# First dilated group by 128-token query tiles and a 256-key window, values copied in blocks of 32 partitions

## Chip, cores, metric

One Trainium2 chip, 8 cores, one program on all of them. The metric is the device time of the slowest core in microseconds (us). Cores 0 to 3 work on one sequence, cores 4 to 7 on the other; each core gets the tokens rolled so that its own 128 rows come first.

## What is computed

Two layers over 512 tokens of width 1024, all in float32. The change is in layer A, a mixer of three dilated window groups over 8 heads of width 128, beside a memory attention (4 heads, 256 memory rows) and a gate:

```
DIL_GROUPS = ((128, 1), (512, 4), (2048, 16))
...
s = einsum(q, k) * E**-0.5                # within a window, per residue of the dilation
s = where(valid, s - slope * distance, -1e30)
p = exp(s - max(s)); l = sum(p)
o = (p / l) @ v;  lse = max + log(l)
...
wts = softmax(lse of the 3 groups);  o = sum(wts * o)
...
y = concat([y_mix, y_mem]) * silu(gate);  x + y @ w_out
```

Group 0 has dilation 1: a query sees keys at a distance of at most 64 tokens. Group 1 has dilation 4 and a distance of at most 64 steps of 4, group 2 dilation 16. Joining the groups by their log-sum-exp is the same as one softmax over the concatenated scores of all groups, and the kernel computes it so.

## The kernel before

**Products.** A float32 product is made from three fp32r matmuls on a high and a low part of each operand (`three`, lines 381 to 383). The parts of the weights are made on the fly: SyncE loads rows of weights into a ring `w_raw`, ScalarE writes `w_hi` (`high`, line 936), VectorE writes `w_lo` as the difference (`low`, line 1241). The q and k columns of a head and group (`("qk", h, g, j)`, j = A11, SUM21, DIFF, CROSS, FALL, A12, A22) are a 2x2 block product in 7 instead of 8 quarter products, for which GpSimd adds quarters of the weights (`sum_weights`, line 641, four `tensor_tensor` of 128x512 for each unit of seven). One product is 4 x 3 matmuls of 128x256. They go in turn to three PSUM banks (0, 1, 7). Within a unit, A11, DIFF, FALL and A22 share one bank, SUM21 and CROSS a second, A12 has the third. ScalarE takes A11, SUM21, DIFF and A22 out of PSUM (line 977), VectorE adds CROSS, FALL and A12 (line 1257); each of these frees the bank for the next product in it. So A22 can't start before VectorE has added FALL.

**Order.** `program_steps` writes the order of the steps out by hand, and every engine walks through the same list. Of each head h come four value steps `("v", h, t)` (24 matmuls of 128x384 each, 128 tokens a step) and three units of seven products. `parts_by_step` gives, for each step, the weight parts that ScalarE and VectorE make "now" and "ahead": ahead up to LOOK = 3072 columns, some six quarters. So the work of step n on VectorE is: its own work, then the low part of a weight needed six products later. The instructions of an engine run in that order. The part `(h, 0, A22)` is made at step A11 of unit 0, `(h, 1, A11)` at SUM21, `(h, 1, SUM21)` at DIFF, `(h, 1, DIFF)` at CROSS, and so on. GpSimd's sums for unit 1 wait until the low part of `(h, 0, A22)` is done (the ring has no room before), those for unit 2 until that of `(h, 1, A22)` is, which is made at A11 of unit 1.

**Attention of head h-1** is put between the steps of head h. The tokens are stored in the order of their residue modulo 4.
- S (one for each residue r, 128 queries): three fp32r matmuls of 128x512 into bank 2 (group 0 against all 512 keys), and two f32 products of 128x128 into bank 3 (groups 1 and 2, line 771; an f32 product is two instructions). S(0) to S(3) stand before v(1), v(2), v(3) and A11 of unit 0.
- VectorE adds bias and takes the minimum (lines 1458 and 1460), joins the two minima (1463); ScalarE takes exp (945) with the sum; VectorE takes the reciprocal (1320) and scales the tile (1322).
- T: six transposes of 128x128 (line 777) into banks 4 and 5, two copies out by ScalarE (1090, 1091). T(0) and T(1) stand in the value steps, T(2) before FALL of unit 0, T(3) before SUM21 of unit 1.
- PV: for group 0 four f32 products of 128x512 (782, eight instructions), for groups 1 and 2 eight of 128x128 (786), before A12 of unit 1. VectorE multiplies the result into y (1479).
- Before S(0), at v(0), the q and k rows of group 0 are split into `qk_hi` by one ScalarE copy of 128x1024 (1038) and `qk_lo` by one VectorE subtraction (1417).
- GpSimd halves the bias tile (line 657, 128x2304) once the last S of a head is through, behind the sums of the head's third unit.

Head 7's attention stands among the gate units 2 and 3 that follow, and then `wout` begins.

Of the kernel before, what the change touches and what calls it, by code (L numbers as in the profile page):

```python
# [28 lines left out]
F32 = mybir.dt.float32  # L29
# [18 lines left out]
NG = 3  # L48
# [32 lines left out]
UNITS = ("gate", "qm", "qk")  # L81

# [3 lines left out]
VW = NG * HD  # L86
# [3 lines left out]
CHUNKED = ("vm", "vmB", "q", "vv", "kk", "qmB", "gc", "wo")  # L90


def program_steps():
# [11 lines left out]
    for h in range(DIL_HEADS):  # L105
        products = [p for g in range(NG) for p in unit("qk", h, g)]
        cuts = [0, 4, 8, 12, 15, 18, 21]
        pieces = [[("v", h, t)] for t in range(NT)] + [products[a:b] for a, b in zip(cuts, cuts[1:])]
        for u, piece in enumerate(pieces):
            if h == 0:  # L110
                if u >= 4 and u % 2 == 0:
                    steps.append(("MPV", (u - 4) // 2))
                if 2 <= u <= 9:
                    steps.append(("MT", u - 2))
                if 1 <= u <= 8:
                    steps.append(("MS", u - 1))
            else:
                steps += [("MPV", MEM_HEADS - 1)] if (h, u) == (1, 0) else []
                steps += {1: [("S", h - 1, 0)], 2: [("S", h - 1, 1)], 3: [("S", h - 1, 2), ("T", h - 1, 0)],
                          4: [("S", h - 1, 3), ("T", h - 1, 1)], 5: [("T", h - 1, 2)], 6: [("T", h - 1, 3)],  # L120
                          7: [("PV", h - 1)]}.get(u, [])
            steps += piece
    h = DIL_HEADS - 1
    late = unit("gate", 2) + unit("gate", 3)
    steps += late[:2] + [("S", h, 0)] + late[2:5] + [("S", h, 1), ("T", h, 0)] + late[5:8] + [("S", h, 2), ("T", h, 1)] + late[8:11]
    steps += [("S", h, 3), ("T", h, 2)] + late[11:] + [("T", h, 3), ("PV", h)]
# [170 lines left out]
def splits_qk(step):  # L297

    if step[0] == "v" and step[1] > 0 and step[2] == 0:
        return step[1] - 1  # L300
    return DIL_HEADS - 1 if step == ("gate", LATE, A11) else None


def later_exp(step):

    return step[2] == NT - 1 and step[1] < DIL_HEADS - 1


# [21 lines left out]
def banks_of(step):  # L330
# [18 lines left out]
    if kind == "yT":  # L349
        return [(0, 1, 7)[step[1]]]  # L350
    if kind == "wo":
        return [2 + step[1]]
    return {"sumx": [6], "summ": [6], "sumx1": [6, 7], "gates": [0, 1], "vm": [0, 1], "vmB": [0, 1], "S": [2, 3], "T": [4, 5],
# [20 lines left out]
def first_of(step):  # L374

    return step[:-1] + (0,)

# [22 lines left out]
def build(nc, A):  # L400
# [8 lines left out]
    with top:  # L409
# [6 lines left out]
        cell = [sb("cell0", [P, 1]), sb("cell1", [P, 1])]  # L416
        small = sb("small", [P, 80])
# [26 lines left out]
        bias = sb("bias", [P, NT * SEQ + 2 * P], stack=layer_a)  # L444
        qk = sb("qk", [P, 2 * NG, SEQ], stack=layer_a)
        recalled = ExitStack()
        kmT = sb("kmT", [P, MEM_HEADS, NMEM], stack=recalled)
        vm = sb("vm", [P, MC, MEM_W], stack=recalled)
        recalled.close()

        qk_hi, qk_lo = (sb(n, [P, 2, SEQ], F32R, stack=layer_a) for n in ("qk_hi", "qk_lo"))
        v = [sb("v0", [P, NT, VW], stack=layer_a), None]
        qm = sb("qm", [P, MEM_HEADS, SEQ], stack=layer_a)
        memory = ExitStack()
        m_hi, m_lo = (sb(n, [P, KC, NMEM], F32R, stack=memory) for n in ("m_hi", "m_lo"))
        memory.close()
        pT0 = sb("pT0", [P, NT, SEQ], stack=layer_a)
        pT12 = sb("pT12", [P, 2, SEQ], stack=layer_a)
        v[1] = sb("v1", [P, NT, VW], stack=layer_a)
        p = [sb(f"p{i}", [P, SEQ + 2 * P], stack=layer_a) for i in range(2)]  # L460
# [35 lines left out]
        def block_y(at, n=1):  # L496
# [14 lines left out]
        m_var, m_tmp = p[0][:, 0:NMEM], p[0][:, NMEM:2 * NMEM]  # L511
# [6 lines left out]
        var_tok, tmp_tok = small[:, 66:70], small[:, 70:74]  # L518

# [14 lines left out]
        (neg_done, exp_done, p_ready, mneg_done, mexp_done, mp_ready, ymem_done, yh_done, yl_done) = (  # L534
            sem("a_" + n) for n in ("neg_done", "exp_done", "p_ready", "mneg_done", "mexp_done", "mp_ready", "ymem_done", "yh_done", "yl_done"))
# [21 lines left out]
        def unit_rows(step):  # L557

            if step[0] == "gate":
                return [y[:, f, :] if f < KC else qm[:, f - KC, :] for f in GATE_UNITS[step[1]]]  # L560
            if step[0] == "qm":
                return [qm[:, 2 * step[1] + i, :] for i in range(2)]
            return [qk[:, 2 * step[2] + i, :] for i in range(2)]
# [9 lines left out]

        def res(a):
# [3 lines left out]
        def nat(a):  # L578
            return a.rearrange("p (i r) -> p i r", r=RES)

# [95 lines left out]
        def _(pe):  # L676
# [39 lines left out]
            for n, step in enumerate(STEPS):  # L716
# [5 lines left out]
                if kind in ("sumx", "summ"):  # L722
# [3 lines left out]
                    for k in range(0, KC, 2):  # L726

                        pe.wait_ge(pair_done, ((0 if kind == "sumx" else KC) + k) // 2 + 1)
                        sq = qk[:, k, 0:w] if k < 6 else pT12[:, k - 6, 0:w]
                        mm = pe.matmul(z[:, 0:w], ones[:], sq, start=(k == 0), stop=(k == KC - 2))  # L730
# [30 lines left out]
                elif kind == "S":  # L761
                    _, hd, r = step
                    if r == 0:
# [4 lines left out]
                    q = slice(r * P, (r + 1) * P)  # L768
                    three(pe, bank[2][:], [a[:, 0, q] for a in (qk_hi, qk_lo)], [a[:, 1, :] for a in (qk_hi, qk_lo)], True, True)
# [951 lines left out]
```

## Time and profile before

| | us |
|---|---|
| runs of the kernel | 947.59, 951.14, 951.66 (median 951.14) |
| profiled execution, its own time | 959.62 |
| its span on the slowest core (core 0) | 957.4 |
| spans of the eight cores | 957.4, 952.5, 952.6, 950.8, 954.0, 943.8, 943.4, 951.1 |
| granted TensorE clock, mean of cores 0 to 3 / 4 to 7 | 0.947 to 0.948 / 0.956 to 0.961 |
| busy on core 0: TensorE, VectorE, ScalarE, GpSimd | 885.6, 593.5, 470.3, 253.9 |

The heads take some 63 us each, from about 183 us (head 0) to 640 us (end of head 7's units); the attention of head 7 ends near 681 us. The profile is of core 0. TensorE's instructions are pipelined: what one costs is the distance from its start to the next one's start, or its share in the chain that ended last, not its duration.

### The profile page before, as it was taken

The page shows a single profiled execution, that of the slowest core. Times are in us where ns is not written, and L with a number is a line of the kernel's source. Part 1 is how long each engine was busy: PE and PEld are TensorE (multiplying, and loading weights), DVE is VectorE, ACT ScalarE, POOL GpSimd, SP SyncE. Part 2 cuts the span into 40 slices and gives each one's busy share as a digit, 9 for nine tenths or more (in the row PEclk, how much of TensorE's full clock was granted, in tenths as well). Part 3 has the DMA queues.
Part 4 walks back from the last instruction along what each step waited for, and adds up shares of the span by engine and source line. Part 5 has one row for each costly group of instructions (what it writes and reads, how often), then busy time and mean ns, then how long its engine had stood idle before and what let it go on. Part 6 is the DMA issues. An engine that isn't in the chain of part 4 may idle for free.

```text
span 957.4 us, 14175 instructions; the slowest of 8 cores (943.4 to 957.4 us)
## 1 busy us (share of the span) xinstructions
PE 885.6 (93%) x5394; PEld 797.4 (83%) x5394; DVE 593.5 (62%) x1029; ACT 470.3 (49%) x926; POOL 253.9 (27%) x151
## 2 busy tenths in 40 slices
PE   2888999999999999999999999998999989999975
PEld 1678979899998998999989999988788776888864
DVE  4977644666557655665576656677663554547865
ACT  4736444555445444463444443645642435445564
POOL 1724022222526416235173252461100100000000
PEclk9989999999999999899998998999989999998889
DMA  9122540141211310412123113122622542215562
GB/s 269 46 89 89 165 143 23 34 144 55 78 67 56 121 46 34 143 56 77 45 78 122 45 63 115 66 78 100 198 88 99 165 143 85 80 55 178 175 184 102
DMA packets 22123, 95.72 MB, mean 100 GB/s; under 512 B 2532, under 2 KB 2548, under 8 KB 21672
## 3 DMA queue, kind: packets, MB, share of 16 engines
q1 hardware_dynamic: 20304, 87.04, 27.0%
q0 software_dynamic: 1664, 7.49, 2.6%
q8 instruction: 44, 0.72, 0.3%
q10 hardware_dynamic: 88, 0.28, 0.1%
q14 instruction: 23, 0.19, 0.1%
HBM read 94.28 MB, written 0.52 MB: 99 GB/s over the span
## 4 chain that ended last, share of the span: by engine, by line
PE 71%; DVE 14%; ACT 6%; issue 5%; DMA 3%; POOL 2%; ACTq 0%; DVEq 0%; POOLq 0%
PE bank L381 20%; PE bank L383 19%; PE bank L382 19%; DVE w_lo L1241 6%; PE bank L782 3%; ACT w_hi L936 3%; POOL w_raw L641 2%; PE bank L777 2%; PE bank L786 1%; DMA b_wg<-in_wg 1%; PE bank L771 1%; DVE qk_lo L1417 1%; ACT p L945 1%; DMA gains<-in_gains 1%; PE bank L864 1%
## 5 line engine op out<-in xcount | busy, mean ns | idle before, releaser
L1241 DVE TENSOR_TENSOR w_lo<-w_raw,w_hi 128x512 fp32r<-128x512 f32 (+1 forms) x396 | 342.2, 893 | 163.2 <-ACT w_hi L936 161.4
L641 POOL TENSOR_TENSOR w_raw<-w_raw 128x512 f32<-128x512 f32 x120 | 189.2, 1587 | 375.3 <-DVE w_lo L1241 248.1
L936 ACT ACTIVATE w_hi<-w_raw 128x512 fp32r<-128x512 f32 (+1 forms) x396 | 239.6, 642 | 89.3 <-POOL w_raw L641 59.4
L381 PE MATMUL bank<-w_hi,h_hi 128*128 128x384 f32 (+1 forms) x392 | 148.3, 378 | 7.3 <-DVE w_lo L1241 4.8
L381 PE MATMUL bank<-t_hi,w_hi 128*128 128x256 f32 x480 | 140.1, 292 | 13.3 <-DVE qk L1257 8.1
L382 PE MATMUL bank<-w_lo,h_hi 128*128 128x384 f32 (+1 forms) x392 | 143.2, 365 | 0.0
L383 PE MATMUL bank<-w_hi,h_lo 128*128 128x384 f32 (+1 forms) x392 | 143.1, 365 | 0.0
L383 PE MATMUL bank<-t_hi,w_lo 128*128 128x256 f32 x480 | 136.6, 285 | 0.0
L382 PE MATMUL bank<-t_lo,w_hi 128*128 128x256 f32 x480 | 136.5, 284 | 0.0
L381 PE MATMUL bank<-h_hi,w_hi 128*128 128x256 f32 (+1 forms) x400 | 122.3, 306 | 15.1 <-DVE h_lo L1306 7.8
L382 PE MATMUL bank<-h_lo,w_hi 128*128 128x256 f32 (+1 forms) x400 | 119.7, 299 | 0.0
L383 PE MATMUL bank<-h_hi,w_lo 128*128 128x256 f32 (+1 forms) x400 | 119.6, 299 | 0.0
L381 PEld LDWEIGHTS bank<-t_hi,w_hi 128*128 128x128 f32 x480 | 92.9, 194 | 16.3 <-DVE qk L1257 9.9
L381 PEld LDWEIGHTS bank<-h_hi,w_hi 128*128 128x128 f32 x400 | 78.2, 196 | 20.2 <-DVE h_lo L1306 9.5
L382 PEld LDWEIGHTS bank<-t_lo,w_hi 128*128 128x128 f32 x480 | 93.0, 194 | 0.1
L383 PEld LDWEIGHTS bank<-t_hi,w_lo 128*128 128x128 f32 x480 | 93.0, 194 | 0.0
L381 PEld LDWEIGHTS bank<-w_hi,h_hi 128*128 128x128 f32 x392 | 77.8, 199 | 15.4 <-issue 8.7
L382 PEld LDWEIGHTS bank<-w_lo,h_hi 128*128 128x128 f32 x392 | 77.9, 199 | 5.3 <-issue 0.2
L383 PEld LDWEIGHTS bank<-w_hi,h_lo 128*128 128x128 f32 x392 | 77.5, 198 | 5.7
L383 PEld LDWEIGHTS bank<-h_hi,w_lo 128*128 128x128 f32 x400 | 78.1, 195 | 2.1
L382 PEld LDWEIGHTS bank<-h_lo,w_hi 128*128 128x128 f32 x400 | 78.3, 196 | 1.9
L977 ACT ACTIVATE qk<-bank 128x256 f32<-128x256 f32 x96 | 36.7, 382 | 81.5 <-PE bank L383 81.5
(281 smaller groups left out, 1311.2 us busy)
## 6 DMA issues: line engine op xcount, KB each, us to landing
w_raw<-in_weights SPq DMA_DIRECT2D x83, 512.0 KB, 4.5
w_raw<-in_weights SPq DMA_DIRECT2D x52, 768.0 KB, 5.3
y<-in_xT SPq DMA_DIRECT2D x4, 512.0 KB, 8.0
y<-in_mT POOLq DMA_DIRECT2D x2, 1024.0 KB, 8.2
x<-in_xN POOLq DMA_DIRECT2D x4, 512.0 KB, 8.4
bias<-in_bias POOLq DMA_DIRECT2D x1, 1152.0 KB, 14.4
b_later<-in_later POOLq DMA_DIRECT2D x1, 576.0 KB, 5.7
b_masks<-in_masks POOLq DMA_DIRECT2D x1, 512.0 KB, 6.9
```

The costliest lines, as they stand in the source:

```text
L381: pe.matmul(out, a[0], b[0], start=first, stop=False, skip_group_check=True)
L382: pe.matmul(out, a[0], b[1], start=False, stop=False, skip_group_check=True)
L383: return pe.matmul(out, a[1], b[0], start=False, stop=last, skip_group_check=True)
L641: pool.tensor_tensor(out, a, b, op).then_inc(sum_done, 1)
L771: mm = pe.matmul(bank[3][:, (g - 1) * P:g * P], qk[:, 2 * g, q], qk[:, 2 * g + 1, q], start=(g == 1), stop=(g == 2), skip_group_check=True)
L777: mm = pe.transpose(bank[4 + c // 4][:, c % 4 * P:(c % 4 + 1) * P], p[r % 2][:, c * P:(c + 1) * P], ident[:])
L782: pe.matmul(z[:], v[hd % 2][:, r, 0:HD], pT0[:, r, :], start=(r == 0), stop=False, skip_group_check=True)
L786: mm = pe.matmul(z[:, q], v[hd % 2][:, r, g * HD:(g + 1) * HD], pT12[:, g - 1, q], start=False, stop=(r == NT - 1 and g == 2), skip_group_ ...
L864: mm = pe.matmul(z[:, c], left[:, c], right[:, c], start=(e == 0), stop=(e == GH - 1), skip_group_check=True)
L936: act.activation(w_hi[:, PART_PLACE[k]:PART_PLACE[k] + PART_SIZE[k]], raw_part(k), ACT.Copy).then_inc(hi_done, 1)
L977: act.activation(out, bank[b][:, 0:width], func, **kw).then_inc(free[b], 1)
L1241: dve.tensor_tensor(w_lo[:, c], raw_part(k), w_hi[:, c].bitcast(F32), ALU.subtract).then_inc(lo_done, 1)
```

## The change

- **Scores.** The queries of group 0 are taken in four tiles u of 128 consecutive tokens (shifted by 64), each against the 256 keys that lie around it, stored in the order of tile, residue, place. S(u) is now three fp32r matmuls of 128x256 and the two f32 products of 128x128, all in one bank (2 or 3 in turn). For this q and k of group 0 are copied in new orders: `q_hi` by four copies of 128 columns, `k_hi` by one of 512 and one of 128 (ScalarE, at CROSS of unit 1), `q_lo` and `k_lo` by the same six subtractions (VectorE, at FALL of unit 1). The q of groups 1 and 2 are copied by ScalarE in the tiles' order (eight copies of 128 columns: four at SUM21 of unit 2, four at the next v(0)).
- **Softmax.** In a tile, the 256 scores of group 0 and the 256 of groups 1 and 2 of one partition belong to different tokens. Minimum, exp and sum are taken for each half and tile (eight of 256 columns each). Then the halves are joined across partitions for all tiles at once: `join_lows` on VectorE (four minima and one subtraction on [32 or 128]x8 elements, at SUM21 of unit 0), one small exp on ScalarE (at DIFF), `join_sums` on VectorE (a product, four additions, a reciprocal, a product, at CROSS) and eight scalings of 128x256 (four at CROSS, four at FALL).
- **T** has four transposes against a permuted identity and one copy of 128x512. T(0) to T(3) stand before A11, SUM21, DIFF and CROSS of unit 1. PV stays before A12 of unit 1, its group 0 part with four products of 128x256. VectorE multiplies into y in two pieces (4x112 and 4x16 columns).
- **Values.** ScalarE takes a value step out by one copy of 256 columns (groups 1, 2) and four of 32 partitions x 128 columns (group 0).
- The exp of a tile is run one step later than S: at the end of the following value step or of A11. The bias tile has 2048 columns instead of 2304; `vm`, `kmT`, `m_hi` and others share memory in a new way.
- **Head 7.** S(0) to S(3) stand before SUM21, DIFF, CROSS and FALL of gate unit 2, the joins at A12, A22 and the next A11, T(0) to T(2) before CROSS, FALL and A12 of gate unit 3, T(3) and PV at its end.

The diff, cut to its core:

```diff
+def join_turns(e):
+    return (5, 6, 7) if e < DIL_HEADS - 1 else (9, 10, 11)
+def attention_turns(e):
+    scores, turned, product = ((1, 2, 3, 4), (11, 12, 13, 14), 16) if e < DIL_HEADS - 1 else ((5, 6, 7, 8), (14, 15, 16), None)
...
                 elif kind == "S":
-                    three(pe, bank[2][:], [a[:, 0, q] for a in (qk_hi, qk_lo)], [a[:, 1, :] for a in (qk_hi, qk_lo)], True, True)
+                        pe.wait_ge(q12_done, 2 * (hd + 1))
+                    three(pe, z[:, 0:2 * P], [a[:, u * P:(u + 1) * P] for a in (q_hi, q_lo)],
+                          [a[:, u * P:(u + 2) * P] for a in (k_hi, k_lo)], True, False)
...
                 elif kind == "T":
-                    for c in range(6):
-                        mm = pe.transpose(bank[4 + c // 4][:, c % 4 * P:(c % 4 + 1) * P], p[r % 2][:, c * P:(c + 1) * P], ident[:])
+                    turned = strided(ident[:], QW * u, *crossed(QW, u), (1, QW))
+                    for c in range(NT):
+                        mm = pe.transpose(z[:, c * P:(c + 1) * P], p[:, u, c * P:(c + 1) * P], turned)
...
                 elif kind == "v":
                     after(act, step)
-                    take(step, v[step[1] % 2][:, step[2], :], bs[0], width=VW)
+                    r, of, home = step[2], bank[bs[0]], v[step[1] % 2]
+                    act.activation(home[:, r, HD:], of[:, HD:VW], ACT.Copy)
+                    for w in range(NT):
+                        x = act.activation(home[QW * r:QW * (r + 1), w, 0:HD], of[QW * w:QW * (w + 1), 0:HD], ACT.Copy)
+                    x.then_inc(free[bs[0]], 1)
...
+                if kind == "qk" and step[2:] == (1, CROSS):
...
+                    for u in range(NT):
+                        act.activation(tile_home(q_hi[:], u, u * P, 0), tile_tokens(query_rows(0), u), ACT.Copy)
+                    act.activation(window_tiles(k_hi[:, 0:SEQ]), key_tiles(qk[:, 1, :]), ACT.Copy)
+                    act.activation(window_tiles(k_hi[:, SEQ:])[:, 0], key_tiles(qk[:, 1, :])[:, 0], ACT.Copy).then_inc(qkh_done, 1)
                 highs(MAKE_AHEAD[n])
...
+            def join_lows(hd):
+                dve.wait_ge(exp_done, NT * (hd + 1))
+                for b in range(NT):
+                    own.add(dve.tensor_tensor(block_of(best_s, b), block_of(low_s, b), same_token(low_s, b), ALU.min))
                 own.wait()
+                dve.tensor_tensor(part_s, best_s, low_s, ALU.subtract).then_inc(gap_done, 1)
+            def join_sums(hd):
+                dve.wait_ge(weigh_done, hd + 1)
+                own.add(dve.tensor_tensor(sum_s, sum_s, part_s, ALU.mult))
...
+                    own.add(dve.tensor_tensor(block_of(all_s, b), block_of(sum_s, b), same_token(sum_s, b), ALU.add))
...
+                if kind == "qk" and step[2:] == (1, FALL):
+                    dve.wait_ge(qkh_done, step[1] + 1)
+                    for u in range(NT):
+                        dve.tensor_tensor(tile_home(q_lo[:], u, u * P, 0), tile_tokens(query_rows(0), u),
+                                          tile_home(q_hi[:], u, u * P, 0).bitcast(F32), ALU.subtract)
...
+                if joins(step, LOWEST) is not None:
+                    join_lows(joins(step, LOWEST))
                 lows(MAKE_AHEAD[n])
-                if n > 0 and STEPS[n - 1][0] == "S" and not later_exp(STEPS[n - 1]):
-                    scale_probs(*STEPS[n - 1][1:])
+                if joins(step, SUMMED) is not None:
+                    join_sums(joins(step, SUMMED))
+                    scale_probs(joins(step, SUMMED), range(0, 2))
+                if joins(step, SUMMED, 1) is not None:
+                    scale_probs(joins(step, SUMMED, 1), range(2, NT))
```

## Rows read from the trace of the kernel before

**Rows 1.** The page: busy us, share of the span and instructions of each engine.

```profile
PE 885.6 (93%) x5394; PEld 797.4 (83%) x5394; DVE 593.5 (62%) x1029; ACT 470.3 (49%) x926; POOL 253.9 (27%) x151
```

**Rows 2.** Waits of TensorE, 245 to 683 us: us in total, times, longest.

```profile
PE bank L381 <- DVE qk L1257: 6.1, 7, 1.0
...
PE bank L381 <- DVE qk_lo L1417: 2.1, 4, 0.6
```

**Rows 3.** The chain that ended last, head 3's units: start, us, what.

```profile
405.68 0.23 PE bank L381
...
406.38 0.44 PE bank L771 x4
406.82 0.66 PE bank L777 x6
...
426.69 0.12 PE bank L383
...
433.22 3.44 PE bank L782 x8
436.66 1.78 PE bank L786 x16
```

**Rows 4.** Timeline of TensorE, same head, unit 0: A22 starts.

```profile
423.68 0.39 PE L381 MATMUL bank<-t_hi,w_hi 128*128 128x256 f32 x1 [0.97 <-DVE qk L1257]
```

**Rows 5.** Timeline of VectorE, same unit.

```profile
416.75 0.69 DVE L1241 TENSOR_TENSOR w_lo<-w_raw,w_hi 128x512 fp32r<-128x512 f32 x1 [0.62 <-ACT w_hi L936]
417.36 0.16 DVE L1320 RECIPROCAL small<-small 128x1 f32<-128x1 f32 x1
417.56 0.62 DVE L1322 TENSOR_SCALAR p<-p,small 128x768 f32<-128x768 f32 x1
418.10 3.49 DVE L1241 TENSOR_TENSOR w_lo<-w_raw,w_hi 128x512 fp32r<-128x512 f32 x2
...
421.84 1.45 DVE L1241 TENSOR_TENSOR w_lo<-w_raw,w_hi 128x512 fp32r<-128x512 f32 x1
423.21 0.41 DVE L1257 TENSOR_TENSOR qk<-qk,bank 128x256 f32<-128x256 f32 x1
```

**Rows 6.** Timeline of GpSimd, the same head: sums for units 1, 2, then the bias.

```profile
417.62 6.81 POOL L641 TENSOR_TENSOR w_raw<-w_raw 128x512 f32<-128x512 f32 x4 [21.09 <-DVE w_lo L1241]
428.64 6.45 POOL L641 TENSOR_TENSOR w_raw<-w_raw 128x512 f32<-128x512 f32 x4 [4.22 <-DVE w_lo L1241]
435.06 6.47 POOL L657 TENSOR_SCALAR bias<-bias 128x2304 f32<-128x2304 f32 x1
```

**Rows 7.** Timeline of ScalarE ahead of those sums.

```profile
411.68 0.49 ACT L977 ACTIVATE v<-bank 128x384 f32<-128x384 f32 x1 [0.89 <-PE bank L383]
...
415.19 0.93 ACT L945 ACTIVATE p<-p,small 128x768 f32<-128x768 f32 x1
...
416.11 0.62 ACT L936 ACTIVATE w_hi<-w_raw 128x512 fp32r<-128x512 f32 x1
```

**Rows 8.** Groups by line and form, whole span: a ScalarE eviction of 256 columns.

```profile
L977 ACT ACTIVATE qk<-bank 128x256 f32<-128x256 f32 x96 | 36.7, 382 | 81.5 <-PE bank L383 81.5
```

**Rows 9.** Timeline of VectorE, memory attention: two scalings of 256 columns.

```profile
187.02 0.62 DVE L1332 TENSOR_SCALAR p<-p,small 128x256 f32<-128x256 f32 x2
```

**Rows 10.** Timelines of VectorE and GpSimd where a one-column subtraction meets sums.

```profile
647.14 1.22 DVE L1463 TENSOR_TENSOR small<-small 128x1 f32<-128x1 f32 x1
...
645.14 3.21 POOL L641 TENSOR_TENSOR w_raw<-w_raw 128x512 f32<-128x512 f32 x2 [4.86 <-DVE w_lo L1241]
```

**Rows 11.** Timeline of VectorE under the bias operation of rows 6.

```profile
440.25 1.38 DVE L1241 TENSOR_TENSOR w_lo<-w_raw,w_hi 128x512 fp32r<-128x512 f32 x1
```

**Rows 12.** Windows: stretch, TensorE, its loads, VectorE, ScalarE, GpSimd, granted clock, DMA.

```profile
389.00:401.00 12.00, 11.37 (x58) 10.79 (x57) 9.51 (x14) 5.55 (x10) 6.88 (x4) 0.81 0.37 127
...
626.00:681.00 55.00, 49.52 (x373) 45.69 (x372) 39.72 (x78) 31.91 (x66) 18.68 (x13) 1.00 0.34 106
681.00:752.00 71.00, 71.00 (x287) 58.85 (x286) 34.76 (x64) 24.83 (x47) 0.53 (x1) 0.88 0.33 115
```

More of the change, by code:

```diff
@@ L90, with turn_of, joins @@
 CHUNKED = ("vm", "vmB", "q", "vv", "kk", "qmB", "gc", "wo")
+LOWEST, WEIGHTS, SUMMED = range(3)
+def join_turns(e):
+    return (5, 6, 7) if e < DIL_HEADS - 1 else (9, 10, 11)
+def attention_turns(e):
+    scores, turned, product = ((1, 2, 3, 4), (11, 12, 13, 14), 16) if e < DIL_HEADS - 1 else ((5, 6, 7, 8), (14, 15, 16), None)
+    turns = {at: [("S", u)] for u, at in enumerate(scores)}
+    for u, at in enumerate(turned):
+        turns[at] = [("T", u)]
+    return {**turns, product: [("PV",)]}
+def turn_of(step):
+    if step[0] == "v" and step[1] > 0:
+        return step[1] - 1, step[2]
+    if step[0] == "qk" and step[1] > 0:
+        return step[1] - 1, NT + 7 * step[2] + step[3]
+    if step[0] == "gate" and step[1] >= LATE:
+        return DIL_HEADS - 1, NT + 7 * (step[1] - LATE) + step[2]
+    return None
+def joins(step, what, later=0):
+    at = turn_of(step)
+    return at[0] if at is not None and at[1] == join_turns(at[0])[what] + later else None
 def program_steps():
@@ L294 @@
 QUARTERS = {A11: (0, 0), A12: (0, 1), A22: (1, 1)}
[L297 to L306, printed above, removed]
 def first_banks():
@@ L518, in build @@
         var_tok, tmp_tok = small[:, 66:70], small[:, 70:74]
+        (low_s, sum_s, best_s, part_s, all_s, factor_s) = (small[:, 80 + 8 * i:88 + 8 * i].rearrange("p (g u) -> p g u", u=NT) for i in range(6))
         step_done = sem("step_done")
@@ L562, in unit_rows @@
                 return [qm[:, 2 * step[1] + i, :] for i in range(2)]
-            return [qk[:, 2 * step[2] + i, :] for i in range(2)]
+            return [query_rows(step[2]), qk[:, 1, :] if step[2] == 0 else k12[:, step[2] - 1, :]]
         def after(engine, step):
@@ L963, in product @@
                 after(act, step)
+                if step[0] == "qk" and step[2:] == (2, A11):
+                    act.wait_ge(qkl_done, step[1] + 1)
                 take(step, out, bs[0], width=HALF)
@@ L1008, in level_exps, with move_queries @@
                 act.activation(part, part, ACT.Exp, scale=1.0 / TAU).then_inc(e_done, 1)
+            def move_queries(hd, g):
+                for j in (CROSS, FALL, A12, A22):
+                    moved(act, ("qk", hd, g, j))
+                for u in range(NT):
+                    x = act.activation(tile_home(q12[:, g - 1, :], u, 0, P), tile_tokens(query_rows(g), u), ACT.Copy)
+                x.then_inc(q12_done, 1)
             act.preload_act_table_set("natural_log_exp_and_others")
@@ L1030, in _ @@
                 highs(MAKE_NOW[n])
-                if splits_qk(step) is not None:
-                    hd = splits_qk(step)
-                    if hd == 0:
-                        after(act, ("MPV", MEM_HEADS - 1))
-                    for j in (CROSS, FALL, A12, A22):
-                        moved(act, ("qk", hd, 0, j))
-                    act.activation(qk_hi[:], qk[:, 0:2, :], ACT.Copy).then_inc(qkh_done, 1)
+                if turn_of(step) is not None and turn_of(step)[1] == (0 if kind == "v" else NT):
+                    if kind == "v" or step[1:] == (LATE, A11):
+                        move_queries(turn_of(step)[0], 2)
                 if kind == "gates":
```

268 lines of the change are left out of this document (156 added, 112 removed).

## Prediction

> **What bounds the kernel now.** The page comes first: TensorE is busy 93% of the span [rows 1]. The waits of TensorE over the heads come next, since only what TensorE waits for can be given back: 7 waits of up to 1.0 us for VectorE's additions (line 1257), one a head, and 4 for `qk_lo` with 2.1 us in all [rows 2]. So a head of 63 us is TensorE's stream of work plus less than 2 us. That says where time can be saved (instructions of TensorE), but not that it will be: the timelines of the other engines must show that they can keep up with a shorter stream. They show a chain that is already too late once a head. At 416.75 VectorE makes the low part of (h, 0, A22) [rows 5]; it releases GpSimd's sums at 417.62 [rows 6]; two sums later ScalarE and VectorE make `w_hi` and `w_lo` of (h, 1, DIFF) (421.84 [rows 5]); behind it, in program order, stands the addition of FALL at 423.21 [rows 5], which frees the bank for A22 at 423.68, 0.97 us too late [rows 4]. From the start of the sums to A22 it is 6.06 us, and no part of that is TensorE's.
>
> **TensorE's stream gets shorter.** S: a matmul of 128x512 takes 0.23 us of the chain and one of 128x256 0.12 [rows 3], so 12 x 0.115 = 1.4 us a head. T: six transposes are 0.66, so 8 fewer are 0.9. PV: the eight instructions of 128x512 take 3.44 [rows 3]; half the columns give 1.7. Sum 4.0 a head, 32 us for eight. The 0.44 and 1.78 us of groups 1 and 2 stay. The split of q and k leaves v(0) for unit 1, a unit and a value step ahead of S(0), so the wait of 2.1 / 4 = 0.5 us goes: 4 us in all. What is late there next is the copy of group 2's queries at v(0): four of 128 columns, below 4 x 0.38 [rows 8] = 1.5 us, against a value step of 24 x 0.17 = 4.2 us (0.17 lies between 0.12 and 0.23 [rows 3], by columns), so hidden. If nothing else moved: 951.1 - 36 = 915.
>
> **ScalarE's share.** It gains work in the value steps: an eviction becomes five copies instead of one, and an exp follows each. 256 columns take 0.38 and 384 take 0.49 [rows 7, 8], so 128 take some 0.28, of which about 0.1 overlaps the next: 0.3 + 4 x 0.2 = 1.1 us in place of 0.4. Bounds: 0.6 (the small ones nearly free) to 1.9 (each 0.38 [rows 8]). From the eviction of v(3) to the end of the w_hi of (h, 0, A22) it then runs 1.1, exp of S(2) 1.0, two w_hi 1.1, A11 0.3, exp of S(3) 1.0 (0.93 for 768 columns [rows 7], two reads of the sum instead of one), w_hi 0.6: 5.1 us. Before, 411.68 to 416.73 [rows 7] is 5.05: T(1)'s copies and two pauses went. So GpSimd's sums start as late after v(3) as before, 5.9 us, while TensorE is now at A22 much earlier: S(3) ends 0.6 us after that eviction starts, and six products of 12 x 0.12 = 1.44 us end at 9.2.
>
> **The joins stand in the chain.** Between the w_lo of (h, 1, DIFF) and the addition of FALL, VectorE now has `join_sums` and four scalings, all at CROSS. A small operation with a wait behind it takes 0.20 (417.36 to 417.56 [rows 5]): product, additions, reciprocal, product give 4 x 0.2 and 0.2 for the three additions that need no wait, 1.0 us. Two scalings of 256 are 0.62 [rows 9], four 1.24. `join_lows` (0.6 us) comes earlier, while VectorE waits for sums; I take 0 for it. Its upper bound comes from the place where a small operation meets GpSimd [rows 10]: a subtraction of one column took 1.22 us and ended at 648.36, with GpSimd's second sum, which ended at 645.14 + 3.21 = 648.35. Two-input operations on VectorE wait for the running GpSimd operation, however small they are. The join has five of them just as four sums start; some slip in ahead and between, so 0 to 2 us. A22 can then start at 5.9 + 6.1 + 1.0 + 1.24 = 14.2 us, TensorE is there at 9.2: a wait of 5.0 in place of 1.0. **Growth 4.0 us a head** (bounds 3 to 6).
>
> The Trainium skill, GPSIMD Engine Reference, section Key points, says that VectorE contends with GpSimd also with one input, in a two-port mode. By it the scalings could wait as well when sums still run, and the 4.0 would be up to 5.3; no row here shows a scaling held up.
>
> **The split of q and k meets the bias.** At FALL of unit 1 VectorE gets six subtractions, 1152 columns; at 0.69 for 512 [rows 5] that is 1.5 us. TensorE has slack there, for PV follows: 3.44 + 1.78 - 1.7 = 3.5 us, then A12, A22 and A11 of unit 2 (4.3 us), and only SUM21 needs the bank of A12's addition: 7.8 us after FALL ends (433.22 [rows 3]). But the bias starts 1.9 us after FALL ended (435.06 [rows 6]). It is one operation, 6.47 x 8/9 = 5.75 us now. Under it, a w_lo that began at 440.25 ended at 441.63, 0.1 us after the bias (435.06 + 6.47 = 441.53), having taken 1.38 in place of 0.69 [rows 5, 6, 11]: it was held. ScalarE's six copies at CROSS (1.5 us [rows 8]) put off w_hi and so the addition of FALL to some 2 us after FALL; one subtraction gets in, and the other five, a w_lo, the product into y and A12's addition come behind the bias: 7.6 + 1.3 + 0.7 + 0.8 + 0.35 (the product by the 0.69 of 512 columns, cut in two; the addition 0.41 [rows 5]), less 0.4 of overlaps, 10.3. **A wait of 2.5 us a head** (bounds 0, if they get in first or share, and 4.5). Nothing like it is there before.
>
> **Cheap edits.** Two-bank S and T, the small exp, the copies of group 1's queries (0.8 us of ScalarE in unit 2, where it idles) and the y product in two pieces cost TensorE nothing; the two T moved into unit 1 go with it. The smaller bias takes 0.7 us off each bias operation, counted above. Head 7 has no bias operation behind it and its joins fall in gate units with waits already; I give it -4.0 - 0.5 and no charge (bound +3).
>
> **Sum.** Seven heads: -4.0 - 0.5 + 4.0 + 2.5 = +2.0, +14; head 7 -4.5; +9.5 us. The profiled execution took 959.6, 8.5 above the median of the runs; against the median 951.1 it gives **961**. A difference of 0.5% (4.8 us) is about what a measurement here can tell from none.
>
> **Rivals.**
> - *Only the joins bite.* The subtractions slip ahead of the bias. For it: the two events are 0.1 us apart in my count. Against: whichever comes first, only one operation does. Seven heads at -0.5, head 7 -4.5: 943. Chance 0.20.
> - *TensorE stays the bound* (the other side: faster). The joins are absorbed because VectorE, 62% busy [rows 1], is further ahead than the program order suggests. It decides at A22 of unit 0: if FALL is added within 9.2 us of v(3)'s eviction, all 36 us are kept: 915; with one of the waits half there, 930. Against: before, that addition came at 11.9 us with less work ahead of it. Chance 0.16.
> - *The clock pays it back.* In each head there is a stretch of some 12 us at a granted 0.81 with TensorE hardly pausing, 1.00 where it was busy 49.5 of 55 us, and 0.88 where it never paused [rows 12]. With 8 us of waits a head the slow stretches (12 x 0.19 = 2.3 us a head) may vanish: 961 - 16 = 945. Chance 0.10.
> - *Both waits at their upper bounds*, evictions of 1.9 us delaying the sums: +2.4 a head more, 978. Chance 0.10.
>
> The Trainium skill, TensorE: Matmul & The Clock Gate, section Seeing it yourself, has a current limiter that holds a whole die at 13/16 while three of its cores run dense matmuls; the granted 0.81 [rows 12] fits that. By it the third rival needs pauses on several cores at once, which the same program on all cores would give.
>
> **How the numbers follow.** The forecast has 0.44, with a range of its own of 952 to 974. Faster by over 0.5%: 0.16, 0.14 of the first rival and 0.06 of the clock's, 0.36. Within: 0.20, from those two and the lower edge of the forecast. Slower: 0.44. The range, 925 to 978, leaves out the full gain and the worst end.
>
> **What would show it.** Right: TensorE's busy time falls by some 30 us, its waits for VectorE's additions rise from 1 to about 5 us at A22 of unit 0, with the small joins between w_lo and FALL, and a second wait of 2 to 3 us at SUM21 of unit 2 with VectorE's subtractions held under the bias. The waits for `qk_lo` are gone. Wrong: seven waits still near 1 us, or no wait in unit 2; or busy time that falls far less than 30 us, which would mean the 256-column matmuls cost more than 0.12. A clock of 1.00 throughout the heads would speak for the third rival.

## The result, and the profile after

The changed kernel is slower: 973.3 us in the median (972.6 to 975.5, 4 runs) against 951.4, a ratio of 1.0248 (95% interval 1.0212 to 1.0283). The forecast was 961; +22 us came where +9.9 stood. Its range, 925 to 978, holds the result. In some executions of any of these kernels the cores of a die show a lower granted clock and the time is some per cent longer; a ratio compares executions without that, so a median given beside it can lie higher. The profiled execution took 975.45 us, span 973.6 on core 1; against the profiled one of before (959.6) that is +15.8 us, since that one lay 8.5 above its median. The other 6 us lie between executions, not in a part of the change. On the other chips of the experiments below the kernel before took 958.5 to 959.4 us in the median.

The page of the changed kernel, busy us by engine, and the chain by engine:

```profile
PE 857.8 (88%) x5330; PEld 783.7 (80%) x5330; DVE 586.2 (60%) x1141; ACT 509.4 (52%) x1198; POOL 232.7 (24%) x151
...
PE 57%; DVE 23%; ACT 9%; issue 7%; DMA 3%; POOL 0%; ACTq 0%; DVEq 0%; POOLq 0%
```

TensorE works 27.8 us less than before and its share falls from 93% [rows 1] to 88%, while VectorE holds 23% of the chain: time went from a stream that bounds to one that waits. Where, the starts of the score matmuls of groups 1 and 2 tell (first view: that line, whole span; second: the same line in a window around head 7; columns: least, median, largest duration, first and last start):

```profile
L836 PE MATMUL bank<-k,q x128: 272/275/275, 211.8 to 674.3; 128*128 128x128 f32 x128
...
L836 PE MATMUL bank<-k,q x16: 272/275/275, 666.9 to 674.3; 128*128 128x128 f32 x16
```

From the first score of head 0 to the first of head 7 it is 455.1 us, 65.0 a head. In the kernel before:

```profile
L771 PE MATMUL bank<-qk x128: 271/275/308, 206.0 to 666.1; 128*128 128x128 f32 x128
...
L771 PE MATMUL bank<-qk x16: 271/275/275, 645.3 to 666.1; 128*128 128x128 f32 x16
```

439.3 us, 62.8 a head (61.8 to 62.8 over the eight cores, the short ones at a granted clock of 0.98 against 0.96; 64.6 to 65.0 in the changed kernel). I call this the **period**. In the seventh period the two kernels do not do quite the same: before, two gate products stand ahead of head 7's first score, in the changed kernel one. So 12 x 0.12 = 1.4 us of work have moved from the seven periods to the stretch behind them. The profiled difference of 16.2 us in span is: 15.8 in these seven periods; 5.8 ahead of head 0's first score; 5.5 given back behind head 7's first score (1.4 up to the end of group 0's product with the values, 4.1 in what follows, where the granted clock was 0.92 before and 0.96 after on the mean of 700 to 960 us). With the moved product put back it is 17.2 in the heads and 2.8 given back by head 7.

Busy times over the seven periods, of before and of after (PE, PEld, DVE, ACT, POOL, granted clock, DMA share, GB/s):

```profile
205.80:645.10 439.30, 428.00 (x2970) 406.82 (x2969) 276.06 (x480) 206.36 (x412) 181.33 (x92) 0.96 0.22 76
```

```profile
211.70:666.80 455.10, 407.86 (x2903) 400.00 (x2902) 268.16 (x576) 238.72 (x648) 161.72 (x92) 0.95 0.22 74
```

A head is 61.1 busy + 1.6 waiting before, 58.3 + 6.7 after. The waits of TensorE in that window of the changed kernel (us in total, times, longest), beside [rows 2]:

```profile
PE bank L411 <- DVE qk L1352: 40.2, 14, 5.6
PE bank L411 <- ACT qk L1056: 4.5, 7, 1.0
PE bank L411 <- DVE k L1352: 1.5, 1, 1.5
```

One wait of 5.56 us in every head, and 0.18 for the other seven of the 14. TensorE behind the long one, the third of the seven (start, us):

```profile
373.01 0.58 PE L411 MATMUL bank<-t_hi,w_hi 128*128 128x256 f32 x1 [5.56 <-DVE qk L1352]
373.39 0.42 PE L412 MATMUL bank<-t_lo,w_hi 128*128 128x256 f32 x1
373.61 0.41 PE L413 MATMUL bank<-t_hi,w_lo 128*128 128x256 f32 x1
```

It is A22 of unit 0. VectorE in the same stretch:

```profile
363.20 1.77 DVE L1417 TENSOR_TENSOR small<-small 32x8 f32<-32x8 f32 x4
365.00 1.21 DVE L1419 TENSOR_TENSOR small<-small 128x8 f32<-128x8 f32 x1
...
368.43 0.41 DVE L1352 TENSOR_TENSOR qk<-qk,bank 128x256 f32<-128x256 f32 x1
368.76 1.42 DVE L1336 TENSOR_TENSOR w_lo<-w_raw,w_hi 128x512 fp32r<-128x512 f32 x1
370.10 0.15 DVE L1424 TENSOR_TENSOR small<-small 128x8 f32<-128x8 f32 x1
370.29 0.73 DVE L1427 TENSOR_TENSOR small<-small 32x8 f32<-32x8 f32 x4
371.05 0.20 DVE L1429 RECIPROCAL small<-small 128x8 f32<-128x8 f32 x1
371.28 0.17 DVE L1431 TENSOR_TENSOR small<-small 128x8 f32<-128x8 f32 x1
371.49 1.14 DVE L1439 TENSOR_SCALAR p<-p,small 128x256 f32<-128x256 f32 x4
372.54 0.41 DVE L1352 TENSOR_TENSOR qk<-qk,bank 128x256 f32<-128x256 f32 x1
```

Read it from the last row upwards: the addition of FALL frees the bank; ahead of it stand four scalings (1.14) and the joining of the sums (1.35), near the forecast (1.24 and 1.0). The joining of the lows took 1.77 + 1.21 us for five tiny operations, with GpSimd's sums running; where no sums ran, in head 7, the same five took 0.72 + 0.17 us. The sums beside them:

```profile
363.45 6.17 POOL L706 TENSOR_TENSOR w_raw<-w_raw 128x512 f32<-128x512 f32 x4 [17.59 <-DVE w_lo L1336]
```

The forecast also had its two moments about right. Counted from ScalarE's eviction of v(3), TensorE came to A22 after 10.5 us (9.2 forecast) and could start it after 16.0 (14.2 forecast).

And this no step of mine had: the granted clock behind the wait (windows of the same head).

```profile
366.00:371.00 5.00, 1.45 (x13) 1.24 (x11) 4.67 (x10) 2.51 (x5) 3.48 (x3) 1.00 0.00 0
371.00:373.00 2.00, 0.00 (x0) 0.00 (x0) 1.90 (x9) 0.00 (x0) 0.00 (x0) 0.61 0.00 0
373.00:378.00 5.00, 4.99 (x23) 4.99 (x24) 3.24 (x8) 1.45 (x3) 0.00 (x0) 0.50 0.49 161
378.00:380.00 2.00, 2.00 (x18) 2.00 (x17) 0.08 (x1) 1.02 (x3) 0.00 (x0) 0.93 0.00 0
```

TensorE comes back at 1.2 GHz, half speed: its matmuls stand 0.21 us apart instead of 0.12, for some 5 us. The 1.0 us wait at this place before had no such thing behind it.

The second forecast wait, at SUM21 of unit 2, is missing. VectorE, GpSimd and TensorE there:

```profile
387.56 3.99 DVE L1736 TENSOR_TENSOR q_lo<-qk,q_hi 128x128 fp32r<-128x128 f32 x4
391.47 0.68 DVE L1738 TENSOR_TENSOR k_lo<-qk,k_hi 128x512 fp32r<-128x512 f32 x1
392.07 0.28 DVE L1739 TENSOR_TENSOR k_lo<-qk,k_hi 128x128 fp32r<-128x128 f32 x1
...
393.54 0.41 DVE L1352 TENSOR_TENSOR qk<-qk,bank 128x256 f32<-128x256 f32 x1
```

```profile
386.71 5.82 POOL L722 TENSOR_SCALAR bias<-bias 128x2048 f32<-128x2048 f32 x1
```

```profile
385.83 1.89 PE L855 MATMUL bank<-pT,v 128*128 128x256 f32 x8
387.56 1.95 PE L859 MATMUL bank<-pT,v 128*128 128x128 f32 x16
...
394.00 0.39 PE L411 MATMUL bank<-t_hi,w_hi 128*128 128x256 f32 x1 [0.18 <-DVE qk L1352]
```

The subtractions were held: four of 128 columns took 3.99 us under the bias (one of them 3.39, the others 0.28). But the hold did not last until the bias was done, as the forecast had it: the fourth ended at 391.55, the bias at 392.53, and the subtraction of 512 columns between them took 0.68 us, no more than without any bias. A12's addition ended at 393.95, 8.1 us after the product FALL of unit 1 (its end is the start of the value product, 385.83), and not 10.3 after it; TensorE needed the bank at 8.0.

### The profile page after: what moved, and what is told of

It reads as the page before. It is cut to its first block, busy times and chain, and to the rows that moved or that the text cites. A ratio compares the mean times of both kernels' runs of the same rounds, so it can differ in the third digit from the quotient of the medians.

```text
span 973.6 us, 14446 instructions; the slowest of 8 cores (963.6 to 973.6 us)
## 1 busy us (share of the span) xinstructions
PE 857.8 (88%) x5330; PEld 783.7 (80%) x5330; DVE 586.2 (60%) x1141; ACT 509.4 (52%) x1198; POOL 232.7 (24%) x151
## 4 chain that ended last, share of the span: by engine, by line
PE 57%; DVE 23%; ACT 9%; issue 7%; DMA 3%; POOL 0%; ACTq 0%; DVEq 0%; POOLq 0%
PE bank L411 17%; PE bank L412 16%; PE bank L413 16%; DVE w_lo L1336 7%; ACT w_hi L1009 4%; DVE q_lo L1736 3%; ACT p L1021 2%; DMA b_wg<-in_wg 1%; PE bank L843 1%; DVE small L1417 1%; PE bank L836 1%; DVE small L1419 1%; DVE p L1439 1%; DVE qk L1352 1%; DMA gains<-in_gains 1%
## 5 line engine op out<-in xcount | busy, mean ns | idle before, releaser
L1336 DVE TENSOR_TENSOR w_lo<-w_raw,w_hi 128x512 fp32r<-128x512 f32 (+1 forms) x396 | 309.4, 813 | 221.4 <-ACT w_hi L1009 221.0
L706 POOL TENSOR_TENSOR w_raw<-w_raw 128x512 f32<-128x512 f32 x120 | 172.7, 1450 | 418.2 <-DVE w_lo L1336 300.6
L411 PE MATMUL bank<-t_hi,w_hi 128*128 128x256 f32 x480 | 145.3, 303 | 55.7 <-DVE qk L1352 40.2
L413 PE MATMUL bank<-t_hi,w_lo 128*128 128x256 f32 x480 | 139.8, 291 | 0.0
L412 PE MATMUL bank<-t_lo,w_hi 128*128 128x256 f32 x480 | 139.7, 291 | 0.0
L411 PE MATMUL bank<-h_hi,w_hi 128*128 128x256 f32 (+1 forms) x400 | 126.1, 315 | 15.0 <-DVE h_lo L1401 8.9
L412 PEld LDWEIGHTS bank<-t_lo,w_hi 128*128 128x128 f32 x480 | 96.0, 200 | 0.3 <-issue 0.2
L413 PEld LDWEIGHTS bank<-t_hi,w_lo 128*128 128x128 f32 x480 | 96.0, 200 | 0.0
L412 PEld LDWEIGHTS bank<-w_lo,h_hi 128*128 128x128 f32 x392 | 75.2, 192 | 5.2
L1056 ACT ACTIVATE qk<-bank 128x256 f32<-128x256 f32 x64 | 24.4, 381 | 59.0 <-PE bank L413 58.7
```

What stands on the lines that cost most here:

```text
L411: pe.matmul(out, a[0], b[0], start=first, stop=False, skip_group_check=True)
L412: pe.matmul(out, a[0], b[1], start=False, stop=False, skip_group_check=True)
L413: return pe.matmul(out, a[1], b[0], start=False, stop=last, skip_group_check=True)
L706: pool.tensor_tensor(out, a, b, op).then_inc(sum_done, 1)
L1056: act.activation(out, bank[b][:, 0:width], func, **kw).then_inc(free[b], 1)
L1336: dve.tensor_tensor(w_lo[:, c], raw_part(k), w_hi[:, c].bitcast(F32), ALU.subtract).then_inc(lo_done, 1)
```

## Experiments

The theory after the traces: of what TensorE loses in a head, 4 to 5 us are VectorE's queue ahead of the addition of FALL, and 2 to 3 the half clock behind the wait. Chips and executions differ in long stretches at a granted 0.81 ahead of head 0 and behind head 7, some 6 us ahead of head 0 and up to 20 behind head 7; so the experiments are judged by the period, which agrees to 0.4 us between cores where nothing else is said. The clock given beside a period is the granted mean over 260 to 630 us.

**Sums joined later**

```diff
-    return (5, 6, 7) if e < DIL_HEADS - 1 else (9, 10, 11)
+    return (5, 6, 9) if e < DIL_HEADS - 1 else (9, 10, 11)
```

> Only the joining of the sums and the four scalings of heads 0 to 6 stand two turns later on VectorE (behind product A12's add, not behind CROSS's); the product FALL's add no longer stands behind them. Theory (the wait at A22 is VectorE's queue: join of the sums 1.36 us + four scalings 1.14 us + the lows held under GpSimd): the wait at A22 of unit 0 falls from 5.6 us to about 3.1, and the time by 7 x 2.5 = 17 us or a little more, to about 954; if the half clock behind the wait also goes, by 7 x 2.6 us more, to about 937. Rival (the wait is TensorE's clock or the copies of ScalarE, not this work): A22 still waits over 5 us, time within 4 us of 973.

Measured: 989 us in the median against 958.5 before, too scattered for a ratio. Period 63.3 to 64.5, clock 0.93 to 0.96. In the seven periods of core 0:

```profile
PE bank L411 <- DVE qk L1352: 22.3, 10, 3.1
PE bank L843 <- DVE p L1439: 7.5, 7, 1.9
```

The wait fell from 5.56 to 3.10 us, by the two terms taken out (2.5), so the mechanism holds. The gain did not follow, 1.4 us a head instead of 2.5 or more: T(0) now waits for the scalings, and the half clock stays. The expected 17 us for the move were wrong.

**All joins later**

```diff
-    return (5, 6, 7) if e < DIL_HEADS - 1 else (9, 10, 11)
-    scores, turned, product = ((1, 2, 3, 4), (11, 12, 13, 14), 16) if e < DIL_HEADS - 1 ...
+    return (8, 9, 10) if e < DIL_HEADS - 1 else (9, 10, 11)
+    scores, turned, product = ((1, 2, 3, 4), (12, 13, 14, 15), 17) if e < DIL_HEADS - 1 ...
```

> All of the joining (lows, weights, sums and scalings) of heads 0 to 6 stands at turns 8, 9, 10 instead of 5, 6, 7, the turns of the p tiles one product later each. Theory (joins in VectorE's queue, the lows under GpSimd's three sums counting most): A22's wait of unit 0 falls from 5.6 us to about 2 to 2.5 and the time by at least 7 x 3 = 21 us, to about 950; with the half clock gone as well, 935. What can come back: the turning T(0) waits for the scalings by up to 1 us. Rival (the lows of the weights are late by themselves, because ScalarE's exps of the last two score tiles stand ahead of their copies): A22 waits still 4 us or more, time 960 to 965.

Measured: 979.4 us, ratio 1.0218 (1.0185 to 1.025); period 61.8 to 62.5, clock 0.97. A22 waits 1.8 us, T(0) 1.6. The period fell by about 3 us a head as expected (21 us for seven). The time did not reach the expected 950, and its ratio is hardly below the 1.0248 of the changed kernel: core 1 ran at 0.81 over 700 to 780 us and its stretch from head 7's product with the values to the end took 294 us against 275.5. The rival (A22 still at 4 us) falls.

**Exps of the last two score tiles later**

```diff
-                if n > 0 and STEPS[n - 1][0] == "S":
+                if n > 0 and STEPS[n - 1][0] == "S" and not late_exp(*STEPS[n - 1][1:]):
...
                 highs(MAKE_AHEAD[n])
+                for u, at in ((2, A11), (3, SUM21)):
+                    if kind == "qk" and step[1] > 0 and step[2:] == (0, at):
+                        exp_scores(step[1] - 1, u)
```

(`late_exp` is true for tiles 2 and 3 of heads 0 to 6; the joins stand as in the run before.)

> As the run with all joins later, and the exps of score tiles 2 and 3 of heads 0 to 6 stand behind ScalarE's copies of the weights' high parts instead of ahead of them. Theory (exps of 1.1 us each delay w_hi, that delays w_lo): the wait at A22 of unit 0 goes to about 1 us, TensorE's granted clock does not fall to 0.50 behind it any more, and the time lies 7 x 1 to 2 us below the run before, about 930 to 942. Rival (w_hi is early enough, VectorE alone is behind): no gain beyond 2 us over the run with all joins later.

Measured: 968.2 us, ratio 1.0097 (1.0065 to 1.0128); period 60.4 to 60.6, clock 0.98. The addition is never the reason for a long wait now:

```profile
PE bank L848 <- DVE p L1447: 19.4, 7, 2.8
PE bank L416 <- DVE qk L1360: 2.1, 7, 0.3
```

The exps did delay the high parts, about 1.5 us a head. The half clock did not go: it followed the wait to T(0), now 2.8 us (behind one of these waits the granted clock was 0.69, then 0.50, over 3.6 us). So the time missed the expected 930 to 942 as well; the stretches at 0.81 stood ahead of head 0 on all eight cores.

**Memory steps of head 0 where they were**

```diff
-                u = i if i < NT else NT + (i - NT) // 3
-                if i < NT or (i - NT) % 3 == 0:
+                cuts = [0, 4, 8, 12, 15, 18]
+                u = i if i < NT else NT + cuts.index(i - NT) if i - NT in cuts else None
+                if u is not None:
```

This version also leaves out the fourth product of the memory attention with its values, 1.7 us of TensorE (its four instructions take 1.72 us from start to start where they run).

> Only head 0 differs: the memory attention's steps stand between its products at the places they had before (after 4, 8, 12, 15 and 18 products instead of every 3). Theory (the closer memory steps made TensorE wait 2.3 us at 145.7 us and then run at half clock): those waits go back to under 1.5 us, the granted clock stays up, and the time falls by 3 to 5 us, to about 969. Rival (head 0's 5.8 us are the stacking of values and copies, not the order): within 1.5 us of 973.

Measured: 997.2 us, ratio 1.0382 (1.0325 to 1.0439), with long stretches at 0.81 again (behind head 7 above all), which stay open. From the first memory score to head 0's first score the cores without such a stretch took 68.5 or 70.1 us, against 71.7 or 73.5 in the changed kernel and 69.3 before: 3.3 less, of which 1.7 is the work left out. The two values of each kernel are half clock or not behind the same 2.3 us wait. A later version with all products (the next but two) took 70.3 or 71.8, so 1.5 less.

**The changed kernel again**

> The changed kernel without any edit, for the chip of this call, so that the three runs beside it have their own base. Both theories: the wait at A22 of unit 0 is 5.5 us in each head, the products behind it run at a granted clock of 0.50, the product of values and probabilities comes every 65.2 us, and the time is 1.02 to 1.03 of the kernel before.

Measured: 988.4 us in the median, ratio 1.0209 (1.0087 to 1.0331), period 64.6 to 65.0, clock 0.95, the same waits.

**Turnings one product later**, on top of the later exps: T at turns 13 to 16, PV at 18.

> As the run with the exps later, and the four turnings of the probabilities (T) and the product with the values (PV) of heads 0 to 6 stand one product later. Theory (what was left of the cost is that the first T waits up to 2.8 us for the scalings, and that TensorE then runs 3 to 4 us at half clock): the period of a head falls from 60.7 us to 57 to 59 us, no wait over 1 us is left in the stage of the heads, and the clock stays at 1.00 there. Rival (a wait of the same length only moves on, to a product that waits for a low part or to the turnings behind GpSimd's bias and its hold on the copies): period 60 us or more.

Measured: 949.8 us in the median, 941.1 at best, against 959.4 and 947.7; no interval. Period 58.9 to 59.1, **clock 1.00 on all eight cores**. T(0) waits 1.3 us, nothing longer is left. The upper end of the expectation.

**The same with the memory steps where they were** (as above, the last product at the start of head 1).

> As the run with the turns later, and the memory attention's steps of head 0 stand where they stood in the kernel before (after 4, 8, 12, 15, 18 products; the last product with the memory's values at the start of head 1). Theory: the first score product of head 0 starts 2 to 3 us earlier than in the run with the turns later, the rest is the same, the time 2 to 3 us lower. Rival (head 0 lost its time to the stacking of values, which stands ahead of its products): no difference beyond 1 us.

Measured: 957.5 us, no interval. Six cores had a stretch at 0.81 ahead of head 0 (76.5 us from the first memory score to head 0's first); the other two took 70.3 and 71.8 there, against 71.7 and 73.3 in the run before, a gain of 1.5 us. Less than the 2 to 3 expected, more than the rival's 1.

**Without the halving of the bias**

```diff
-                    pool.tensor_scalar(bias[:], bias[:], 0.5, None, ALU.mult).then_inc(bias_next, 1)
+                    pool.tensor_scalar(bias[:, 0:1], bias[:, 0:1], 0.5, None, ALU.mult).then_inc(bias_next, 1)
```

> The changed kernel with GpSimd's halving of the bias cut down to one of its 2048 columns (the halving of the rest is left out, so the biases of heads 1 to 7 are those of head 0). My forecast's term (the low part of the queries, held under the halving, makes SUM21 of unit 2 wait 2.5 us in each head): time 17 us below the changed kernel. What the changed kernel's trace says against it (that wait is 0.18 us there): within 3 us of the changed kernel, and the period of a head within 0.4 us of 65.2.

Measured: 996.3 us against 959.4 before, no interval; period 64.6 to 64.7, 0.3 below the control. A22 still waits 5.6 us. The forecast's second wait was worth next to nothing here. The hold itself is real, as the same four subtractions show with no bias beside them:

```profile
393.54 0.88 DVE L1736 TENSOR_TENSOR q_lo<-qk,q_hi 128x128 fp32r<-128x128 f32 x4
```

So the bias holds VectorE for 3.1 us, and the slack at A12's addition swallows all but 0.2 to 0.3 of it.

**TensorE kept busy in the wait**

```diff
+                if kind == "qk" and step[1] > 0 and step[2:] == (0, A22):
+                    need(pe, free[4], USE[("T", step[1] - 1, 0), 4])
+                    for _ in range(40):
+                        pe.transpose(bank[4][:, 0:P], ident[:], ident[:])
```

> The changed kernel with 40 additional transposes of the identity into the idle bank 4, which TensorE issues ahead of the product A22 of unit 0 in heads 0 to 6 and whose results nobody reads; by the 0.11 us of one transpose in the stream they take about 4.4 us of the 5.6 us wait. Theory (the products behind the wait run at a granted clock of 0.50 because TensorE stood idle for 5.6 us, and that costs 2.6 us per head beside the wait): the product A22 starts at the same time, the clock behind it stays at 1.00, and the period of a head falls from 65.2 to 62.6 us, the time by 7 x 2.6 = 18 us. Rival (the half clock has another cause, or work that TensorE was not late with fills the gain): period over 64.5 us.

Measured: 971.4 us in the median, ratio 1.0068 (0.9978 to 1.0158), period 62.8 to 63.0: 2.1 us a head less **by additional work**. The addition of FALL is as late as before, TensorE waits 1.2 us for it instead of 5.6, and the clock around and behind it:

```profile
366.00:371.00 5.00, 3.81 (x34) 3.58 (x33) 4.80 (x17) 0.84 (x3) 0.00 (x0) 1.00 0.24 50
371.00:373.00 2.00, 2.00 (x20) 2.00 (x19) 0.72 (x2) 1.52 (x5) 0.00 (x0) 1.00 0.77 264
```

So the half clock comes with the idle stretch, and costs 2.1 us a head, 15 us in all (2.6 was expected).

**Turnings one product later still**, T at 14 to 17, PV at 19, memory steps as before.

> All that helped together, with the turnings of the probabilities one more product later (turns 14 to 17, the product with the values at 19), the joins at 8, 9, 10, the exps of score tiles 2 and 3 behind the copies of the high parts, the memory steps where they stood before. Theory (the first T's wait of 1.3 us is all that is left of the joins): period of a head 58.0 us instead of 59.4, no idle TensorE over 1 us in the stage, time 5 to 10 us below the version with the turns one product earlier and 1 to 3% below the kernel before. Rival (the turnings now meet the low part of the queries and GpSimd's halving of the bias on VectorE and ScalarE): period 59 us or more.

Measured: ratio 0.9879 (0.9801 to 0.9956), period 59.3 to 60.0. The rival's period came: T(3) waits 0.4 us for ScalarE's copy, which stands behind ScalarE's part of the splitting, and TensorE then waits 1.5 us for the addition of `k` instead of 0.9. The half clock is back too: on core 7 the granted clock fell to 0.50 behind four of the seven waits of 1.5 us, on core 1 behind one of seven.

**First two turnings together**, T at 14, 14, 15, 16.

> As the version with the turns later and the memory steps as before (turnings at 13 to 16, product with the values at 18), but with the first two turnings one behind the other at turn 14, the others at 15 and 16 still. Theory (T(0) at 13 waits 1.3 us for the scalings, and T(3) at 17 collides with the splitting of the queries): both are avoided, period of a head 57.6 to 58.4 us instead of 58.9 to 59.4, time 4 to 8 us below that version. Rival (two turnings together keep two banks busy until ScalarE has moved them, so the wait only moves): 58.9 us or more.

Measured: ratio 0.9795 (0.976 to 0.983), but a period of 58.9 to 59.1: no gain. TensorE waits 1.3 us for ScalarE's copy of a turned tile instead. The rival is right.

**The version with later turns and old memory steps, again**

> The version with the turns later and the memory steps as before once more, unchanged, for an interval of its ratio to the kernel before on this chip. Theory: period of a head 58.9 us from score product to score product as before, ratio 0.975 to 0.995. Rival (its gain in the stage of the heads is given back, because TensorE without idle stretches is held at a granted clock of 0.81 for longer elsewhere): ratio 0.995 or more at the same period.

Measured: 940.3 us against 959.4, **ratio 0.9806 (0.9785 to 0.9827)**, period 58.9 to 59.1. The seven periods on core 4:

```profile
207.60:620.00 412.40, 393.16 (x2901) 384.83 (x2901) 275.41 (x576) 238.90 (x648) 166.95 (x91) 1.00 0.23 80
```

56.2 busy + 2.7 waiting a head. The rival's ratio of 0.995 or more did not come. Core 1 and five others did have a mean of 0.81 over 84 to 222 us, where the changed kernel's profiled core had 0.98, but all eight cores had that in the run with the later exps too, with idle stretches in every head; so it is not shown that fuller heads cause it.

## Why the prediction failed, by its own steps

| term, us a head | forecast | shown |
|---|---|---|
| TensorE's stream (S, T, PV) | -4.0 | -4.8 (61.1 to 56.2, less 0.2 for the moved gate product; in it before's stretches at 0.81) |
| wait for `qk_lo` | -0.5 | -0.3 |
| wait at A22 of unit 0 | +4.0 | +4.6 |
| half clock behind it | none | +2.1 |
| wait at SUM21 of unit 2 | +2.5 | +0.2 |
| wait for a copy of ScalarE | none | +0.6 |
| sum | +2.0 | +2.4 (2.2 by the periods) |

- **The stream.** Right. The matmuls into the value product of group 0 took 1.73 us (385.83 to 387.56) instead of 3.44 [rows 3], the forecast's 1.7. The 0.8 beyond -4.0 lies for the most part in the clock before: on its core 6, granted 0.98, TensorE was busy 60.5 us a head and not 61.1.
- **The wait for `qk_lo`.** The rows had 4 such waits, 2.1 us in all, not one in each head; 0.5 for each of eight heads read too much out of them.
- **The joins in the chain.** Right in place and mechanism. Moving the sums and scalings took just their 2.5 us out of the wait. The lows were taken as 0, with 2 as their bound: of the 2.98 us they took under GpSimd the greater part lay beside the waiting for sums; with them moved too, the wait fell by a further 1.3.
- **The half clock.** This step was missing: it stood at nothing and costs 2.1 us a head. The third rival read the clock only in one direction: that pauses lift the 0.81. They did (no such stretch is left in the heads), but a pause of 5.6 us also cost half the clock for 5 us.
- **The bias.** A term of 2.5 us a head that measured 0.2. VectorE was held under the bias, but the forecast held it to the bias's end, 7.6 us after FALL; VectorE was through with `q_lo` after 5.6. The bias began 0.9 us after FALL and not 1.9, and the fourth subtraction ended 1.0 us before the bias did. What followed took 2.5 us (2.75 forecast), so the addition was there 0.1 us after it was needed. The run without the halving took 0.3 us off a head, near the trace's 0.18 and far from the forecast's 2.5.
- **Head 0, put at nothing.** +5.8 us: 1.5 ahead of the first memory score, 4.3 behind it. Shown: about 1.5 of the latter is the order of the memory steps (every three products), 1.7 the half clock behind a 2.3 us wait, on those cores where it fell. The remaining 1 us is not explained by any run. The 1.5 ahead lie within what cores differ by: the first memory score starts at 135.5 to 139.1 us on the eight cores of the kernel before and at 135.5 to 138.7 in the changed one.
- **Head 7**, put at -4.5: -2.8 with the moved product counted here. In this stretch TensorE waited 2.8 us for an addition of `qm`, 1.6 at T(0) for the scalings (687.75) and 1.1 for the last turned tile, against 2.4 and 2.4 before: the joins, which I had given no charge and a bound of +3, made new waits, some 0.7 us more than the old ones. No run tested this head by itself, so where the other 1 us of the miss lies stays open.
- **The base.** Terms came from an execution 8.5 us above its median; laid on the median, they assume that the changed kernel's median profits as much. Its profiled execution lay only 2.1 above its own.

The near agreement of +2.0 and +2.4 a head is chance: a term that was missing and one that was 2.3 us too large cancel. It also hangs on the core: against cores 5 to 7 of the kernel before (61.8 to 61.9, granted 0.98) a head has grown by 3.1. What made the forecast miss by 12 us is head 0 (5.8), head 7 (1.7), the seven periods (3.2) and the base (6.4), less the tail's 4.1; they add up to 13.0, the difference being rounding and spans set against times.

## To carry to other kernels

A wait that hangs on two moments 1 us or less apart is a range from nothing upwards, and not a term of the sum. Price an idle stretch of TensorE as the stretch plus what the clock does behind it, and if it can't be avoided, see whether harmless work in it pays. A new chain of small operations should stand behind the additions that free banks, not ahead of them: the same change, with joins, exps and turnings placed later (and the memory steps of head 0 where they were), went from 1.0248 to 0.9806 of the kernel before.

## What was not expected of the hardware

- The granted clock fell to 0.50 behind waits of 5.56 us in all heads, and did not with the same wait filled by transposes. Behind one and the same wait of 2.27 us ahead of a memory turning (head 0), core 1 ran at half clock and core 4 did not:

```profile
145.71 0.71 PE L877 MATMUL bank<-ident,p 128*128 128x128 f32 x4 [2.27 <-DVE p L1450]
146.21 1.92 PE L871 MATMUL bank<-kmT,qm 128*128 128x256 f32 x4
```

```profile
146.16 0.66 PE L877 MATMUL bank<-ident,p 128*128 128x128 f32 x4 [2.27 <-DVE p L1450]
146.65 1.03 PE L871 MATMUL bank<-kmT,qm 128*128 128x256 f32 x4
```

The same holds for the waits of 1.5 us in the run with the turnings later still, where it fell behind four of seven on one core and behind one of seven on another. So the length of the last wait alone does not decide; what does stays open.
- The prediction took the stretches at 0.81 for those of a whole die. In the best version cores 6 and 7 had a mean of 0.81 over 84 to 222 us, and cores 4 and 5 of the same die 0.98.
- Scalings with one input are held by GpSimd too. In the best version four took 1.14 us, and four more 2.16 us while sums began at 416.49:

```profile
414.58 1.14 DVE L1449 TENSOR_SCALAR p<-p,small 128x256 f32<-128x256 f32 x4
416.24 2.16 DVE L1449 TENSOR_SCALAR p<-p,small 128x256 f32<-128x256 f32 x4
```

```profile
416.49 6.47 POOL L713 TENSOR_TENSOR w_raw<-w_raw 128x512 f32<-128x512 f32 x4 [6.29 <-DVE w_lo L1346]
```

By the Trainium skill, GPSIMD Engine Reference, section Key points, a one-input operation of VectorE in a two-port mode contends with GpSimd; this trace agrees as far as one-input operations were held, with 1.0 us for four.
